# First two chunks of x as fp32 on SP's queue and rounded on chip, constants on ACT's queue, new planner lengths

## The edit

The first two chunks of x are read as fp32 through SP's queue into the staging buffers of the weights of q and u, and rounded to bf16 on chip: six pieces of each chunk by VectorE, two by GpSimd. The squares of these chunks are taken from the fp32 copy. SP's queue now has the order x0, k, x1, v, q, u, g; q waits until chunk 0 is rounded and squared, u until chunk 1 is, g for the casts of k. The four constants are issued by ScalarE's queue, and the arithmetic on them comes after two items of ScalarE's plan and six of VectorE's. The warm-up has 170 matmuls in place of 240. Many lengths in the planner change, which may change the order of all engines over the whole kernel.

```diff
-NWARM = 240
+NWARM = 170
+def x_engine(c8):
+    return "POOL" if c8 % 4 == 3 else "DVE"
...
+    first_in = [("xs", 0), ("wst", WK), ("xs", 1), ("wst", WV), ("wst", WQ), ("wst", WU), ("wst", WG)]
+    for n, (kind, g) in enumerate(first_in):
+        for q in range(2):
+            ahead = [(kind, g, 0)] if q else [first_in[n - 1] + (1,)] if n else []
+            if kind == "wst" and g in (WQ, WU):
+                ahead += [("xc", g == WU, c8) for c8 in range(8)] + [("sq", g == WU, hh) for hh in range(2)]
+            elif kind == "wst" and g == WG:
+                ahead += casts(WK)
+            P.add("SP", (kind, g, q), 0.5, 0, ahead)
+            P.add("DQ", ("xsd" if kind == "xs" else "wsd", g, q), 3.2 if n or q else 5.4, n, [(kind, g, q)])
+    for c in range(2):
+        for c8 in range(8):
+            e = x_engine(c8)
+            P.add(e, ("xc", c, c8), {"DVE": 0.4, "POOL": 0.7}[e], -1.5, [("xsd", c, c8 // 4)])
...
-            group(("k", c, h), 1.78, base, sources(c, WK, 0) + (bc if c or h > 1 else []), sources(c, WK, 1))
-            P.add("DVE", ("kev", c, h), 0.69, 0, [fin(("k", c, h)), ("rb", c)] + (casts(WK, WG) if c >= 4 else []),
+            group(("k", c, h), 1.735, base, sources(c, WK, 0) + (bc if c or h > 1 else []), sources(c, WK, 1))
+            P.add("DVE", ("kev", c, h), 0.61, 0, [fin(("k", c, h)), ("rb", c)] + (casts(WK, WG) if c >= 4 else []),
...
-            P.add("DVE", ("conv", c, cg), 3.3, 1, [("uev", c, cg)] + [("iu",) + t for t in two] +
+            P.add("DVE", ("conv", c, cg), 3.05, 1, [("uev", c, cg)] + [("iu",) + t for t in two] +
...
-        us = 0.8 if u == 0 else 0.613
+        us = 0.75 if u == 0 else 0.575
...
+        x_stages = [RI[:], stL]
...
         def act_program(e):
             w = Lane(e)
...
+            e.dma_start(out=pv[:], in_=pvec[:, :]).then_inc(d_const, 16)
+            e.dma_start(out=idb[:], in_=cbf[:, :]).then_inc(d_const, 16)
+            e.dma_start(out=BT[:], in_=btab[:, :]).then_inc(d_const, 16)
+            e.dma_start(out=v1sb[:], in_=v1[:, :]).then_inc(d_const, 16)
...
-            for key in order["ACT"]:
+            for n, key in enumerate(order["ACT"]):
+                if n == 2:
+                    constants()
...
+            def chunk(c, c8):
+                w.wait_ge(d_xs[c][c8 // 4], 16)
+                e.tensor_copy(out=X[c][:, c8, :], in_=x_stages[c][:, c8, :]).then_inc(s_xcd, 1)
...
-            for key in order["DVE"]:
+            for n, key in enumerate(order["DVE"]):
+                if n == 6:
+                    constants()
...
+            def first_chunk(c, c8):
+                w.wait_ge(d_xs[c][c8 // 4], 16)
+                e.tensor_copy(out=X[c][:, c8, :], in_=x_stages[c][:, c8, :]).then_inc(s_xcp, 1)
...
-            e.dma_start(out=pv[:], in_=pvec[:, :]).then_inc(d_const, 16)
-            e.dma_start(out=idb[:], in_=cbf[:, :]).then_inc(d_const, 16)
-            e.dma_start(out=BT[:], in_=btab[:, :]).then_inc(d_const, 16)
-            e.dma_start(out=v1sb[:], in_=v1[:, :]).then_inc(d_const, 16)
...
+                elif kind == "xs":
+                    c, q = a
+                    e.dma_start(out=x_stages[c][:, 4 * q:4 * q + 4, :],
+                                in_=xb[c][:, 4 * q:4 * q + 4, :]).then_inc(d_xs[c][q], 16)
```

More of the change, by code:

```diff
@@ L208, in sources @@
     def sources(c, g, q):
-        return [("xd", c, q)] + [("wc", g, c8) for c8 in range(4 * q, 4 * q + 4)]
+        pieces = range(4 * q, 4 * q + 4)
+        return ([("xd", c, q)] if c >= 2 else [("xc", c, c8) for c8 in pieces]) + [("wc", g, c8) for c8 in pieces]
     def both(c, g):
         return sources(c, g, 0) + sources(c, g, 1)
+    first_in = [("xs", 0), ("wst", WK), ("xs", 1), ("wst", WV), ("wst", WQ), ("wst", WU), ("wst", WG)]
[8 more added lines that the diff above has]
+            P.add("DQ", ("xsd" if kind == "xs" else "wsd", g, q), 3.2 if n or q else 5.4, n, [(kind, g, q)])
     for g in range(5):
[L217 to L220, removed]
         for c8 in range(8):
@@ L227, in make_plan @@
         for hh in range(2):
-            P.add("POOL", ("x", c, hh), 0.7, 0.2 if c else -2,
-                  [fin(g) for g in groups_of(c - 2)] if c >= 2 else [("wsd", WK, 0)] if c else [])
-            P.add("DQ", ("xd", c, hh), 3.6 if c or hh else 6.0, 2 * c if c < 2 else 4 * c, [("x", c, hh)])
+            if c >= 2:
+                P.add("POOL", ("x", c, hh), 0.6, 0.2, [fin(g) for g in groups_of(c - 2)])
+                P.add("DQ", ("xd", c, hh), 4.4, 4 * c, [("x", c, hh)])
             prev = ([("F", ("st", c), "a")] if hh else ([("F", ("st", c - 1), "b")] if c else []))
-            P.add("ACT", ("sq", c, hh), 1.84, 1.4 if c else -1, [("xd", c, hh)] + prev)
+            P.add("ACT", ("sq", c, hh), 1.82, 1.4 if c else -1, [("xd" if c >= 2 else "xsd", c, hh)] + prev)
         group(("st", c), 1.0, 2, [("sq", c, 0)], [("sq", c, 1)])
         P.add("DVE", ("ms", c), 0.2, 0.3, [fin(("st", c))], give=("st", c))
-        P.add("POOL", ("pw", c), 1.0, 0, [("ms", c)])
-        P.add("DVE", ("d4", c), 0.7, 0.3, [("pw", c)] + ([fin(("bc", c - 1))] if c else []))
-        group(("bc", c), 0.9, 2, [("d4", c)])
+        P.add("POOL", ("pw", c), 1.15, 0, [("ms", c)])
+        P.add("DVE", ("d4", c), 0.8, 0.3, [("pw", c)] + ([fin(("bc", c - 1))] if c else []))
+        group(("bc", c), 1.4, 2, [("d4", c)])
         old = c - 2
@@ L244, in make_plan @@
         for h in range(4):
[L245 to L246 removed]
+            group(("k", c, h), 1.735, base, sources(c, WK, 0) + (bc if c or h > 1 else []), sources(c, WK, 1))
+            P.add("DVE", ("kev", c, h), 0.61, 0, [fin(("k", c, h)), ("rb", c)] + (casts(WK, WG) if c >= 4 else []),
                   give=("k", c, h))
         for s in range(4):
[L249 to L250 removed]
+            group(("v", c, s), 1.735, base + 1, sources(c, WV, 0) + bc, sources(c, WV, 1))
+            P.add("ACT" if v_on_act(c) else "DVE", ("vev", c, s), 0.6 if v_on_act(c) else 0.67, 0,
                   [fin(("v", c, s)), ("pw", c)] + (casts(WV) if c >= 4 else []), give=("v", c, s))
         for i in range(2):
[L253 to L254 removed]
+            group(("q", c, i), 2.05, base + 2, both(c, WQ) + bc)
+            P.add("DVE", ("qev", c, i), 0.61, 0, [fin(("q", c, i)), ("rb", c)], give=("q", c, i))
         for cg in range(4):
@@ L257, in make_plan @@
             two = [(mm // 4, mm % 4) for mm in ([m - 2] if m >= 2 else [])]
-            group(("u", c, cg), 1.78, base + 3, sources(c, WU, 0) + bc + [("conv",) + t for t in two], sources(c, WU, 1))
-            P.add("DVE", ("uev", c, cg), 0.85, 0, [fin(("u", c, cg)), ("rb", c)] + [("conv",) + t for t in two],
+            group(("u", c, cg), 1.735, base + 3, sources(c, WU, 0) + bc + [("conv",) + t for t in two], sources(c, WU, 1))
+            P.add("DVE", ("uev", c, cg), 0.7, 0, [fin(("u", c, cg)), ("rb", c)] + [("conv",) + t for t in two],
                   give=("u", c, cg))
-            P.add("DVE", ("conv", c, cg), 3.3, 1, [("uev", c, cg)] + [("iu",) + t for t in two] +
+            P.add("DVE", ("conv", c, cg), 3.05, 1, [("uev", c, cg)] + [("iu",) + t for t in two] +
                   [("ucb",) + t for t in two])
-            P.add("POOL", ("ucb", c, cg), 0.8, 0.5, [("conv", c, cg)] + [fin(("z",) + t + (1,)) for t in two])
+            P.add("POOL", ("ucb", c, cg), 0.66, 0.5, [("conv", c, cg)] + [fin(("z",) + t + (1,)) for t in two])
             for w in range(2):
@@ L266, in make_plan @@
                 group(("z", c, cg, w), 0.23, 2, [("ucb", c, cg)] + old)
-                P.add("ACT", ("tz", c, cg, w), 0.62, 1, [fin(("z", c, cg, w))] + old, give=("z", c, cg, w))
+                P.add("ACT", ("tz", c, cg, w), 0.57, 1, [fin(("z", c, cg, w))] + old, give=("z", c, cg, w))
             P.add("ACT", ("ae", c, cg), 0.71, 1.2, [("tz", c, cg, 0)])
[L269 to L272, removed]
+            P.add("POOL", ("W", c, cg), 1.08, 0.6, [("ae", c, cg)] + ([("bx", c - 1, cg)] if c else []))
+            P.add("DVE", ("iu", c, cg), 0.62, 1, [("tz", c, cg, 1), ("conv", c, cg)])
+            P.add("POOL", ("bx", c, cg), 1.62, 0.6, [("sg", c), ("iu", c, cg)])
+            P.add("DVE", ("sc", c, cg), 1.55, 1.1, [("bx", c, cg)] + ([("car", c - 1)] if c else [("fl", 0)]))
         if c == 0:
@@ L275, in make_plan @@
         for i in range(2):
-            group(("g", c, i), 1.9, base + 4, both(c, WG) + bc + ([("mx", c - 1)] if c else []))
-            P.add("DVE", ("gev", c, i), 0.69, 0, [fin(("g", c, i)), ("rb", c)] + ([("mx", c - 1)] if c else []),
+            group(("g", c, i), 2.05, base + 4, both(c, WG) + bc + ([("mx", c - 1)] if c else []))
+            P.add("DVE", ("gev", c, i), 0.61, 0, [fin(("g", c, i)), ("rb", c)] + ([("mx", c - 1)] if c else []),
                   give=("g", c, i))
-        P.add("ACT", ("sg", c), 6.8, 1.6, [("W", c, cg) for cg in range(4)] + [("gev", c, i) for i in range(2)])
```

(113 more changed lines are left out.)

28 lines of the change are left out of this document (13 added, 15 removed).

## What the kernel has to compute

```python
h = rmsnorm(x, norm_mix_g)
q, k, v, lru_u, lru_g = jnp.split(h @ w_in, [512, 1024, 1536, 2048], axis=-1)
attn_out = diff_attention(q, k, v, ...)     # 4 heads, two softmax maps each, causal
u = causal_depthwise_conv(lru_u, conv_w, conv_b)
lru_out = rg_lru(u, ...) * jax.nn.gelu(lru_g)
x = x + jnp.concatenate([attn_out, lru_out], axis=-1) @ w_out
hm = rmsnorm(x, norm_mlp_g)
x = x + jnp.square(jax.nn.relu(hm @ w_up)) @ w_down
return rmsnorm(x, final_g)
```

## The kernel as it stood

| | |
|---|---|
| Median of 3 runs | 1156.1 us (1155.74 to 1157.62) |
| The profiled execution's own time, its span | 1157.24 us, 1156.2 us |
| Spans of the 8 cores | 1144.7 to 1156.2 us |
| TensorE matmul busy | 1073.2 us (93%) |
| ScalarE, VectorE, GpSimd busy | 620.2 (54%), 608.0 (53%), 238.9 us (21%) |
| Granted TensorE clock of the cores | 0.973 to 0.981 |
| Chain that ended last, by engine | PE 76%, issue 6%, ACT 6%, DVE 5%, DMA 5% |

### Its profile

One profiled execution on the slowest core, in us unless ns is written; L12 is line 12 of the kernel. 1 busy time (PEld: TensorE's weight loads), 2 busy tenths in 40 slices (PEclk: granted clock), 3 DMA queues, 4 the chain that ended last, 5 costly groups with the idle time before them and its releaser, 6 DMA issues.

```text
span 1156.2 us, 24824 instructions; the slowest of 8 cores (1144.7 to 1156.2 us)
## 1 busy us (share of the span) xinstructions
PE 1073.2 (93%) x8756; PEld 650.2 (56%) x8880; DVE 608.0 (53%) x1231; ACT 620.2 (54%) x924; POOL 238.9 (21%) x262
## 2 busy tenths in 40 slices
PE   6899878799999999999799999999999899999994
PEld 5366456376767677687677644444444344444441
DVE  1389788586775657636332343433447334434335
ACT  2458597599995999989978521111222221211221
POOL 2223435334151242402321100000003300000000
PEclk8899898899999999999999999999999999999997
DMA  6902020201020200033300473333336533333303
GB/s 139 307 12 39 1 38 2 37 7 34 2 37 2 39 2 2 1 75 75 129 20 3 113 179 74 73 73 73 74 73 151 141 68 79 73 73 73 73 1 145
DMA packets 11495, 75.54 MB, mean 65 GB/s; under 512 B 1392, under 2 KB 1776, under 8 KB 3952
## 3 DMA queue, kind: packets, MB, share of 16 engines
q0 software_dynamic: 7632, 46.40, 21.4%
q1 hardware_dynamic: 3744, 27.56, 6.5%
HBM read 111.97 MB, written 8.39 MB: 104 GB/s over the span
## 4 chain that ended last, share of the span: by engine, by line
PE 76%; issue 6%; ACT 6%; DVE 5%; DMA 5%; POOL 1%; DVEq 0%; ACTq 0%; SPq 0%; POOLq 0%
PE F L624 50%; PE O L753 10%; PE S L732 9%; PE F L677 4%; DMA X<-xb 2%; ACT PT L844 1%; DMA v1sb<-v 1%; PE F L617 1%; DMA X<-xo 1%; ACT SQ L791 1%; DVE UC L1014 1%; ACT L829 1%; PE F L651 1%; DMA V<-win 1%; PE F L647 1%
## 5 line engine op out<-in xcount | busy, mean ns | idle before, releaser
L844 ACT ACTIVATE PT<-S,BT 128x512 bf16<-128x512 f32 x512 | 321.8, 702 | 35.7 <-PE S L732 34.3
L753 PE MATMUL O<-V,PT 128*128 128x129 bf16 x2176 | 211.3, 221 | 19.2 <-ACT PT L844 11.9
L732 PE MATMUL S<-QP,K 128*128 128x128 bf16 x2176 | 211.0, 221 | 3.5 <-ACT PT L844 1.3
L753 PEld LDWEIGHTS O<-V,PT 128*128 128x128 bf16 x2176 | 148.0, 98 | 68.0 <-issue 39.6
L880 ACT ACTIVATE AM<-R 128x512 bf16<-128x512 f32 x64 | 40.2, 629 | 239.3 <-DVE R L1118 237.3
L1118 DVE SCALAR_TENSOR_TENSOR R<-F,RBM 128x512 f32<-128x512 f32 x128 | 88.5, 691 | 132.9 <-PE F L624 130.0
L732 PEld LDWEIGHTS S<-QP,K 128*128 128x128 bf16 x2176 | 146.7, 99 | 18.9 <-issue 8.9
L624 PE MATMUL F<-LM,WS 128*128 128x512 bf16 x621 | 153.2, 380 | 1.1
L624 PE MATMUL F<-AM,WS 128*128 128x512 bf16 x619 | 151.9, 380 | 1.8 <-issue 0.4
L624 PE MATMUL F<-X,WIN 128*128 128x512 bf16 x478 | 121.4, 384 | 10.7 <-DVE K L959 3.5
L624 PE MATMUL F<-HM,WS 128*128 128x512 bf16 x501 | 112.4, 379 | 0.7
(11 more groups left out here) (115 smaller groups left out, 1200.6 us busy)
## 6 DMA issues: line engine op xcount, KB each, us to landing
WS<-wml POOLq DMA_DIRECT2D x36, 1024.0 KB, 12.4
X<-xb POOLq DMA_DIRECT2D x16, 512.0 KB, 7.4
K<-win SPq DMA_DIRECT2D x4, 1024.0 KB, 16.0
X<-xo SPq DMA_DIRECT2D x2, 2048.0 KB, 12.7
K<-xo SPq DMA_DIRECT2D x2, 2048.0 KB, 18.8
yT<-X SPq DMA_DIRECT2D x4, 1024.0 KB, 7.0
yT<-K SPq DMA_DIRECT2D x4, 1024.0 KB, 3.9
V<-win SPq DMA_DIRECT2D x2, 1024.0 KB, 8.7
```

Of the source, the lines that this page charges most:

```text
L732: ins = e.matmul(B[:, c0:c0 + 128], lhsT=kT, rhs=Qp[:, q0:q0 + 128], start=(x == 0 and m == 0), stop=(x == 1 and m == 1 and not is_diag(n)))
L753: ins = e.matmul(O[:, m, o0:o0 + 129], lhsT=Pt[:, p0:p0 + 128], rhs=V[:, kb, h, :], start=(u == 0 and x == 0), stop=(x == 1 and is_diag(n)))
L844: ins = e.activation(out=Pt[:], in_=B[:], func=AF.Exp, bias=BT[:, col:col + 1], scale=0.125)
```

## A guess before measuring

TensorE was taken to wait for x and weights in the first 60 us and be mostly busy behind; 9 to 10 us earlier there, mostly kept, with reordering 2 or 3 us either way, net 9: 1147 us, range 1140 to 1154.

## On the chip

Faster: a run takes 1.1% less time than it did.

The changed kernel takes 1149.65 us (median of 16 runs). The ratio to the kernel before is 0.9894, interval 0.9862 to 0.9926. Medians of the changed kernels are over all their runs (without the few executions in which a die ran at a lower clock they would be up to 0.6 us lower), those of the kernel before leave such executions out.

A forecast was written before the change was run, and what follows sets the result against it.

The forecast's parts named there:

- 9 to 10 us on the loading: First 60 us: loading x0, k, x1 and v on one queue from the start puts TensorE 9 to 10 us earlier at 60 us.
- 2 or 3 us either way on the reordering: Behind the loading: the new planner lengths reorder everything, expected to change the time by 2 or 3 us either way.
- The step that failed first: Start of the kernel: k's projection near 17.5 us (24.4 before), v's near 30 (41.0 before).
- The step on the transfers: Opening loads: 14 x 1.0 MB at 340 GB/s take an estimated 43 us, the last landing near 47 us, 11 us earlier.
- The real work up to 60 us: TensorE up to 60 us: real work grows from about 30.5 us to near 40 us, with few gaps from 17.5 us.
- The step that an earlier start shifts all the rest: Behind 60 us: TensorE is mostly busy, so all work shifts as a whole and most of the gain is kept.
- The strongest way to the other side: At 60 to 240 us: more gaps where engines are nearly full cost over 10 us, giving 1161 us; slower had chance 0.07.

## Afterwards

### Why the total was right and the way to it wrong

**The main cause is the new order from the planner's lengths.** With the new loading and the old lengths the kernel took 1158.6 us, against about 1157.6 for the kernel before; with the new lengths on top, 1149.65. So the lengths are worth 8.9 us on the new loading, and 3.9 us on the old (1153.7). The loading is worth 4.1 us on top of the new lengths and costs 1 us without them, so 5 us of the 8.0 need both. The prediction had put 9 to 10 us on the loading and only 2 or 3 us either way on the reordering. The forecast of 1147 us and its range of 1140 to 1154 held the result by luck: another sum than the one it gave came out near it.

**The step that failed first: k's projection at 17.5 us, v's at 30.** On the slowest cores k starts at 26.1 us and v at 39.5 in the changed kernel, against 24.4 and 40.6 before. About half of the miss of k is the constants. The prediction had no term for them, though the casts of k's weights and, behind them in VectorE's order, the norm of chunk 0 need them. On ScalarE's queue the four ran beside the 1 MB transfers of SP, and the last, of 1 KB, landed 19.9 us after its issue. VectorE and ScalarE stood until 22.4 us. Put back at the head of SP's queue, the same 1 KB took 6.3 us on the slowest core, k started at 21.4 us on the mean of the cores in place of 25.6, and the kernel took 1146.1 us. So moving the constants to ScalarE's queue cost about 3.5 us of what the change could have had. The place in a queue is not all: the kernel before has them at the head of SP's queue too, and the last took 12.3 us there, beside the transfers of chunk 0 that GpSimd had issued. The Trainium skill, page "DMA: Bandwidth & Descriptors", section "Issuing engines are not separate DMA queues", says that transfers started by different engines run on the same 16 DMA engines and interleave, so a second issuer saves only the time of issuing. The trace agrees: the small transfers gained no lane of their own, and the last constant landed 0.2 us behind the second 1 MB half of k's weights.

The other half, from 17.5 to 21.4 us, is the chunk itself and its norm. With the constants first, the second half of chunk 0 lands at 15.2 us, and squares, mean, root and GpSimd's cast follow one behind the other, 6.0 us in all until k starts at 21.2 (slowest core).

**The step on the transfers was mis-sized.** They were to end near 47 us, 11 us earlier; the last landed at 54.0 us on the mean of the cores, 6 us earlier than the 60.1 of before. The 340 GB/s were taken for the whole stretch, but in the first 14 us the changed kernel's slowest core moves 202 GB/s, and 198 with the constants first. The dip at 37 to 40 us is the smaller part: the weights of u need the staging buffer of chunk 1, which was rounded at 36.7 us and squared at 37.3, behind an engine order that the late constants had pushed back, and were issued at 37.35 us. With the constants moved they went out between 31.8 and 33.7 us and the dip is gone, but the last transfer still landed at 52.6. The reading of the slices was loose too: one of the first 14 us moved 45 GB/s, and 340 to 359 were reached at 15.5 to 20 us already, not only from 34.

**The real work up to 60 us did not grow by 9 or 10 us.** Counting each matmul at its full-clock length, the lag at 60 us (the time less the useful work started by then) fell from 31.9 to 29.4 us, 2.5 us. The new loading with the old lengths brings 1.1 of it.

**The step that an earlier start shifts all the rest was right in the main, for a fixed order.** Moving the constants alone made the start 4.2 us and the end 3.5 us earlier in the order of the change, and the start 4.7 and the end 3.1 us earlier (1158.6 to 1155.5) with the old lengths. What the change lacked was the earlier start itself.

**What the new order does, and the clock's part.** Take the lag of the change against that of the new loading with the old lengths. At 60 us the change is 1.4 us ahead; from 60 to 120 us it falls back by 8.6, from 120 to 240 it gains 10.1, from 240 to 480 3.4, from 480 to 700 4.0, and behind 700 it loses 2.5. So 60 to 240 us together bring only 1.5 us, and most of the gain is made at 240 to 700 us. In 120 to 240 us ScalarE works 97.3 us in place of 86.9 and TensorE 107.7 in place of 102.1: more attention is placed there beside the chunks, and TensorE is without useful work 11.5 us in place of 17.8. The granted clock is also higher, 0.99 of full in place of 0.93, and it was tempting to make that the cause. It was tried: 200 empty matmuls in the gaps of the kernel before brought its clock there from 0.93 to 0.99 and the time from 1157.1 to 1156.85 us, within the noise, and 2 us on the mean core. Useful work took 5.5 us less, and the waits, the extra matmuls among them, grew by 3.4. So a higher clock alone does not bring the gain. It is part of it all the same: over the whole span TensorE's time without useful work is nearly the same with the old and the new lengths (89.3 and 87.6 us, on the new loading, warm-up included), and it is the useful matmuls that take 6.0 us less in the new order. How much of that is the clock and how much the order that lets TensorE use it, no run here separates. The Trainium skill, page "TensorE: Matmul & The Clock Gate", section "HAM oscillation — how this bites in real kernels", tells of a kernel whose waits drop TensorE to 1.2 GHz. The trace agrees that it happens, with a granted 0.50, the 1.2 GHz level, at 129 to 133 us in the kernel before, behind a wait of about 3 us; what it costs depends on whether TensorE would otherwise have waited.

**The strongest way to the other side** was an order that leaves more gaps at 60 to 240 us. It happened at 60 to 120 us, where the lag grew by 15.6 us in place of 6.0 in the kernel before, and was more than paid back by 240 us.

**Still open:** which lengths make the better order. With the nine attention lengths alone put back the kernel took 1154.0 us, 4.3 us of the 8.9, lost behind 240 us and on the slower half of the cores. Whether the new order is better because the lengths are nearer to the trace, or by the luck of one order among many, no run here tells.

### What to carry to other kernels

Where a build-time planner orders the engines, treat a change of its lengths as a change of the whole kernel and time it apart from the change that it came with: here it was worth more than twice the loading that gave the change its name, each measured on top of the other. Look at every input of the first dependent work, the 1 KB one too, and put small constants ahead of the bulk, that of every queue, not beside it on another. Before putting a loss down to a low clock, ask whether the engine would have waited anyway.

### What was not expected of the hardware

A transfer of 1 KB issued at 2.46 us on ScalarE's queue, beside 1 MB transfers on SP's, landed 19.9 us later; ahead of them on one queue it took 6.3 us, and 12.3 us ahead of SP's but beside GpSimd's. TensorE's clock could be held up with 200 empty matmuls, and of the 5.5 us of matmul time that this saved 3.4 us came back as waits and as the empty matmuls themselves. The cores of one execution differ by 8 us (1140.0 to 1148.1 us in the changed kernel's profiled run), although all run the same program.
